# 30 of 72 conditioning chunks summed on VectorE with features on partitions, in place of TensorE products, copies and transposes

**Profile.** The page is one execution under the profiler, slowest core; times in us unless marked ns, Lnnn a source line. Parts: engine busy times, 40 slices in busy tenths (PEclk is TensorE's granted clock), DMA queues, the critical chain, the costliest instruction groups (busy, mean ns, idle before and its releaser), DMA issues.

```text
span 1875.3 us, 34682 instructions
## 1 busy us (share of the span) xinstructions
PE 1758.4 (94%) x14792; PEld 1515.0 (81%) x14792; DVE 852.4 (45%) x1703; ACT 747.0 (40%) x1316; POOL 499.1 (27%) x268
## 2 busy tenths in 40 slices
PE   4998998998799999899999899999999989999998
PEld 2778997887679999687788667888888776689998
DVE  1856226675353333534587724222222356744333
ACT  3553522333245465422545334212212344754443
POOL 0245322122024434114233112222222211124443
PEclk8998999999899999999999999999999999999999
DMA  8543345432365545323221232323222336045553
GB/s 326 210 161 115 113 157 194 146 114 92 135 252 180 186 176 179 136 70 134 79 73 41 91 125 107 128 90 112 99 103 96 124 129 254 17 158 183 183 187 123
DMA packets 36583, 261.61 MB, mean 140 GB/s; under 512 B 4048, under 2 KB 4176, under 8 KB 6224
## 3 DMA queue, kind: packets, MB, share of 16 engines
q1 hardware_dynamic: 36432, 259.40, 38.0%
HBM read 258.34 MB, written 1.05 MB: 138 GB/s over the span
## 4 chain that ended last, share of the span: by engine, by line
PE 84%; DVE 7%; ACT 3%; DMA 3%; issue 2%; POOL 1%; SPq 0%; DVEq 0%; ACTq 0%
PE ps L908 20%; PE ps L910 19%; PE ps L909 19%; PE ps L959 3%; PE ps L935 2%; DMA raw<-in_mod 1%; PE ps L925 1%; PE ps L927 1%; PE ps L926 1%; PE ps L1275 1%; PE ps L1263 1%; DVE h_lo L2244 1%; PE ps L967 1%; ACT wh L1644 1%; PE ps L1281 1%
## 5 line engine op out<-in xcount | busy, mean ns | idle before, releaser
L783 POOL TENSOR_TENSOR wl<-raw,wh 128x1024 fp32r<-128x1024 f32 (+1 forms) x179 | 426.6, 2384 | 1126.8 <-ACT wh L1644 1126.8
L908 PE MATMUL ps<-h_hi,wh 128*128 128x256 f32 (+1 forms) x1696 | 547.3, 323 | 6.2 <-POOL wl L783 5.2
L909 PE MATMUL ps<-h_lo,wh 128*128 128x256 f32 (+1 forms) x1696 | 542.4, 320 | 0.0
L910 PE MATMUL ps<-h_hi,wl 128*128 128x256 f32 (+1 forms) x1696 | 542.2, 320 | 0.0
L1644 ACT ACTIVATE wh<-raw 128x1024 fp32r<-128x1024 f32 (+1 forms) x330 | 342.2, 1040 | 407.1 <-PE ps L910 306.9
L908 PEld LDWEIGHTS ps<-h_hi,wh 128*128 128x128 f32 x1696 | 324.3, 191 | 33.2 <-POOL wl L783 6.6
L910 PEld LDWEIGHTS ps<-h_hi,wl 128*128 128x128 f32 x1696 | 324.3, 191 | 22.7
L909 PEld LDWEIGHTS ps<-h_lo,wh 128*128 128x128 f32 x1696 | 324.5, 191 | 22.1
L2185 DVE TENSOR_TENSOR wl<-raw,wh 128x1024 fp32r<-128x1024 f32 (+1 forms) x151 | 189.2, 1253 | 251.3 <-ACT wh L1644 250.9
L908 PE MATMUL ps<-gh,wh 128*128 128x256 f32 (+1 forms) x528 | 169.2, 320 | 0.0
L909 PE MATMUL ps<-gl,wh 128*128 128x256 f32 (+1 forms) x528 | 168.1, 318 | 0.0
(11 more groups left out here) (437 smaller groups left out, 2600.5 us busy)
## 6 DMA issues: line engine op xcount, KB each, us to landing
raw<-in_mod SPq DMA_DIRECT2D x72, 1024.0 KB, 5.1
raw<-in_ffn_in SPq DMA_DIRECT2D x66, 1024.0 KB, 4.8
raw<-in_ffn_out SPq DMA_DIRECT2D x24, 1024.0 KB, 4.8
raw<-in_w_in SPq DMA_DIRECT2D x16, 1024.0 KB, 4.9
raw<-in_w_gate SPq DMA_DIRECT2D x12, 1024.0 KB, 4.8
raw<-in_w_ab SPq DMA_DIRECT2D x12, 1024.0 KB, 4.8
raw<-in_ffn_out SPq DMA_DIRECT2D x12, 768.0 KB, 4.3
raw<-in_w_at SPq DMA_DIRECT2D x5, 1024.0 KB, 5.2
```

The source lines that it names most:

```text
L783: nc.gpsimd.tensor_tensor(wl[e % SPLIT][:, 0:entries[e]["words"]], part(e), wh[e % SPLIT][:, 0:entries[e]["words"]].bitcast(F32), ALU.subt ...
L908: nc.tensor.matmul(b[:, cols], wh[e % SPLIT][:, w], xh(k), start=(k == 0), stop=False)
L909: nc.tensor.matmul(b[:, cols], wh[e % SPLIT][:, w], xl(k), start=False, stop=False)
L910: ins = nc.tensor.matmul(b[:, cols], wl[e % SPLIT][:, w], xh(k), start=False, stop=(k == nk - 1))
```

**Starting point.**

- median of 3 runs: 1874.7 us
- the profiled execution's own time: 1877.16 us
- its span in the profile: 1875.3 us
- TensorE (PE) busy: 1758.4 us, 94%
- VectorE (DVE) busy: 852.4 us, 45%
- ScalarE (ACT) / GpSimd (POOL) busy: 747.0 us, 40% / 499.1 us, 27%
- shares of the chain that ended last: PE 84%, DVE 7%, ACT 3%, DMA 3%
- DMA, mean over the span: 140 GB/s (327 GB/s from 0 to 46.7 us)

**Reference program.**

```python
mod = jax.nn.silu(c) @ w_mod[layer] + b_mod[layer]            # 1024 x 6144
sh1, sc1, g1, sh2, sc2, g2 = jnp.split(mod[:, None, :], 6, axis=-1)
mod_c = jax.nn.silu(c_ctx) @ w_mod[layer] + b_mod[layer]
h = modulate(x, norm1_g[layer], sh1, sc1)                     # rmsnorm * (1 + scale) + shift
hc = modulate(xc, norm1_g[layer], csh1, csc1)
...
x = x + g1 * mix
x = x + g2 * swiglu(modulate(x, norm2_g[layer], sh2, sc2), w_ffn_in[layer], w_ffn_out[layer])
# second block: two layers with ada_w, ada_b in the same way (retention/mLSTM mixer, then window attention)
```

**Patch.** 42 chunks stay on TensorE: the first 10 of layer 0, all 24 of layer 1 and the first 8 of layer 2. The other 30 (14 of layer 0, 16 of layer 2, latent only) are laid out on the host with features on partitions, and the conditioning vector is loaded spread over all 128 partitions (`cond`, 0.5 MB, three times) and put through SiLU by ScalarE. VectorE multiplies the chunk by it and sums along the row with one `tensor_tensor_reduce` of 128 x 1024 for each 128 features, two for each chunk; the bias is the start value. Such a chunk takes a place in the same ring of three and is released when its two sums are done. The places: 2 ahead of the gates, 1 behind each of the 8 gate chunks, 4 in the first network (behind chunks 1, 3, 5, 7), 16 in the second (behind chunks 1 to 16). The 42 that stay keep the old places in order, except that five of the six between the input projection's chunks and the four ahead of the first delta-rule step are gone; so the old places from the second network on fall empty.

```diff
-MODS = 3 * 24
+MOD_IDS = tuple(range(10)) + tuple(range(24, 56))
+MODS = len(MOD_IDS)
+ROW_IDS = tuple(range(10, 24)) + tuple(range(56, 72))
+ROWS_G, ROWS_0 = 10, 14
...
+def row_chunk(nm, j):
+    return {"0": {1: 10, 3: 11, 5: 12, 7: 13}, "1": {j: 13 + j for j in range(1, 17)}}.get(nm, {}).get(j)
...                                                  # make_plan
+    def rows_mod(i):
+        chunk("rmod", i)
+        chunks[-1]["rows"] = i
...
         split("w_in", j, [("qkv", 2 * j), ("qkv", 2 * j + 1)])
-        mod()
+        if j == 2:
+            mod()
...
+    rows_mod(0)
+    rows_mod(1)
     add("gt", 0)
...
             split("w_gate", 4 * b + j, [(gate, 2 * j), (gate, 2 * j + 1)])
+            rows_mod(2 + 4 * b + j)
...
-        if s == 0:
-            mod(4)
-        else:
+        if s > 0:
...                                                  # SyncE
+                if old["name"] == "rmod":
+                    summed(sp, old["i"])
...                                                  # VectorE
+        def row_sums(i):
+            lay, c = ROW_IDS[i] // 24, ROW_IDS[i] % 24
+            which = 2 if i >= ROWS_0 else int(i >= ROWS_G)
+            n = rmod_at[i]
+            dve.wait_ge(sem("cond_ready"), which + 1)
+            chunk_landed(dve, n)
+            for e in range(2):
+                w = raw[n % RAW][:, D * e:D * e + D]
+                o = 2 * c + e
+                V.tensor_tensor_reduce(w, w, cond[which][:], 1.0, S("bmod")[:, 48 * lay + o:48 * lay + o + 1],
+                                       ALU.mult, ALU.add, mods[:, lay, o, 0:1]).then_inc(sem("row_sums"), 1)
...
-        def gates(gate):
+        def gates(gate, first):
             for m in range(KD):
                 ahead(gate, m)
+                if m % 2:
+                    row_sums(first + m // 2)
...                                                  # VectorE, ffn
                         ahead("fa" + nm, j)
                         ahead("fb" + nm, j)
+                        if row_chunk(nm, j) is not None:
+                            row_sums(row_chunk(nm, j))
                         evacuated(dve, "fa" + nm, j)
...
-                        mod(sprinkled(nm, j))
```

More of the change, by code:

```diff
@@ L80 @@
                     ("keep_f", P), ("keep_b", P), ("pos_f", P), ("pos_b", P), ("pair", 4 * P), ("pairx", 4 * P), ("hot", 40)))
-def sprinkled(nm, j):
-    return {"1": (4, 10, 18), "2": (2,)}.get(nm, ()).count(j)
+def row_chunk(nm, j):
+    return {"0": {1: 10, 3: 11, 5: 12, 7: 13}, "1": {j: 13 + j for j in range(1, 17)}}.get(nm, {}).get(j)
 RETENTION_NORM = ((), (("rss", 0),), (("rss", 1), ("rsp", 0), ("rss", 2)), (("rsp", 1), ("rss", 3), ("rsp", 2)))
@@ L188, in ffn @@
                     spread(early)
-                mod(sprinkled(name, j))
+                if row_chunk(name, j) is not None:
+                    rows_mod(row_chunk(name, j))
             for mp in range(KD // 2):
@@ L528, in build @@
     oacc = sb("oacc", [P, 4, L], a2 + 7168)
+    cond = (sb("cond0", [P, D], a2 + 8192), sb("cond1", [P, D], arena + 15360), sb("cond2", [P, D], arena + 15360))
     GRb = sb("GRb", [P, 2, 4, CH], arena + 9216)
@@ L643, in chunk_landed, with summed @@
         eng.wait_ge(landed[n % RAW], 16 * (n // RAW + 1))
+    rmod_at = [n for n, ch in enumerate(chunks) if ch["name"] == "rmod"]
+    def summed(eng, i):
+        eng.wait_ge(sem("row_sums"), 2 * i + 2)
     def entry_split(eng, e):
@@ L757, in _ @@
                     sp.wait_ge(psum_full, old["last"] + 1)
+                if old["name"] == "rmod":
+                    summed(sp, old["i"])
                 for e in old["entries"]:
                     entry_split(sp, e)
+            if (ch["name"], ch["i"]) == ("w_in", 8):
+                sp.dma_start(cond[0][:], dram["cond"][0]).then_inc(sem("cond_in"), 16)
+            if (ch["name"], ch["i"]) == ("rmod", ROWS_G):
+                full(sp, "ydn", KD - 1)
+                sp.dma_start(cond[1][:], dram["cond"][0]).then_inc(sem("cond_in"), 16)
+            if (ch["name"], ch["i"]) == ("rmod", ROWS_0):
+                full(sp, "abo", KD - 1)
+                sp.dma_start(cond[2][:], dram["cond"][1]).then_inc(sem("cond_in"), 16)
             src = dram[ch["name"]][ch["i"]]
@@ L957, in mod_one @@
                     j = k % 4
-                    o = SMALL["cvec"][0] + 16 * min(n // 24, 1) + 2 * k
+                    o = SMALL["cvec"][0] + 16 * min(MOD_IDS[n] // 24, 1) + 2 * k
                     ins = nc.tensor.matmul(b[32 * j:32 * j + 32, 0:256], small[:, o:o + 32],
@@ L1098, in _ @@
         hdense_pair([("qkv", 0), ("qkv", 1)], "a1")
-        mod()
         for m in range(2, 12):
             hdense(("qkv", m), LAT if 4 <= m < 8 else ALL)
-            if m % 2:
+            if m == 5:
                 mod()
@@ L1654, in mod, with condition @@
                     free(A(modrow[:, n % 2, :], bank("modrow", n)[:, 0:256], ACT.Copy), "modrow", n)
+        def condition(i):
+            act.wait_ge(sem("cond_in"), 16 * (i + 1))
+            A(cond[i][:], cond[i][:], ACT.Silu).then_inc(sem("cond_ready"), 1)
         def square(name, k, nm_res, dst=sqh):
@@ L1724, in ffn @@
                         ahead("fb" + nm, j)
-                        mod(sprinkled(nm, j))
+                        if j == 0 and nm in "01":
+                            condition(1 + int(nm))
                     if j > k0:
@@ L1774, in _ @@
                   ACT.Silu).then_inc(sem("conv_done"), 1)
-            if m < 12 and m % 2:
+            if m == 5:
                 mod()
@@ L1800, in _ @@
                     free(A(zsave[:, i, :], bank("z", i)[:, 0:L], ACT.Silu), "z", i)
+                    if i == 3:
+                        condition(0)
                 elif what == "scc":
@@ L2198, in mod @@
                     full(dve, "modcol", n)
-                    lay, c = n // 24, n % 24
+                    lay, c = MOD_IDS[n] // 24, MOD_IDS[n] % 24
                     o = 48 * lay + 2 * c
@@ L2212, in mod @@
                                                     ALU.add, ALU.mult))
+        def row_sums(i):
[9 more added lines that the diff above has]
+                                       ALU.mult, ALU.add, mods[:, lay, o, 0:1]).then_inc(sem("row_sums"), 1)
+            if c == 19:
+                summed(dve, i)
+                k = 2 * lay + 1
+                link(V.scalar_tensor_tensor(coef[:, k, :, 0], mods[:, lay, 32:40, 0], 1.0,
+                                            S("gain")[:, 8 * k:8 * k + 8], ALU.add, ALU.mult))
         def inverse(name):
@@ L2272, in ffn @@
                                         gh[:, i - k0, c0:T].bitcast(F32), ALU.subtract).then_inc(sem("g_split" + nm), 1)
+                if nm == "0":
+                    summed(dve, ROWS_0 - 1)
                 for m in range(KD):
@@ L2369, in _ @@
         ahead("g1", 0)
+        row_sums(0)
+        row_sums(1)
         dve.wait_ge(sem("eG"), 1)
@@ L2373, in _ @@
                              tiny[:, 64:96].rearrange("p (c x) -> p c x", c=NC), GT[:, :, 64:72], ALU.mult))
-        def gates(gate):
+        def gates(gate, first):
             for m in range(KD):
                 ahead(gate, m)
-        gates("g1")
+                if m % 2:
+                    row_sums(first + m // 2)
+        gates("g1", 2)
         for m in range(KD):
@@ L2383, in _ @@
             free(V.tensor_tensor(merged[:, m, :], bank("ysc", m)[:, 0:L], gate0[:, m, :], ALU.mult), "ysc", m)
-        gates("g2")
+        gates("g2", 6)
         for m in range(KD):
@@ L2555, in _ @@
         mod(2)
+        summed(dve, ROWS_G - 1)
         for m in range(KD):
@@ L2913, in _ @@
                      "ao", w_)
+        summed(dve, len(ROW_IDS) - 1)
         project("ato", 2, (LT,))
@@ L2939, in _tiles, with _rows @@
         n // 256, P, 2 * k)
+def _rows(w):
+    k, n = w.shape
+    return np.ascontiguousarray(w.T.reshape(n // 256, 2, P, k).transpose(0, 2, 1, 3)).reshape(n // 256, P, 2 * k)
 def _tokens(x):
@@ L3082, in ffn_in @@
         return _tiles(w.reshape(D, 2, KF, P).transpose(0, 2, 1, 3).reshape(D, 2 * FF))
+    w_mod = (a["w_mod"][0], a["ada_w_2"][0], a["ada_w_2"][1])
     arrays = {
@@ L3086, in layout @@
         "x": _tokens(a["x"][0]), "ctx": _tokens(a["ctx"][0]), "ctx_2": _tokens(a["ctx_2"][0]),
-        "mod": np.concatenate([_chunks(w, 256) for w in (a["w_mod"][0], a["ada_w_2"][0], a["ada_w_2"][1])]),
+        "mod": np.concatenate([_chunks(w, 256) for w in w_mod])[list(MOD_IDS)],
+        "rmod": np.concatenate([_rows(w) for w in w_mod])[list(ROW_IDS)],
+        "cond": np.stack([np.broadcast_to(a[k][0], (P, D)) for k in ("c", "c_2")]),
         "w_in": _tiles(w_in_cols), "w_ba": _chunks(ba, P), "w_mg": _chunks(mg, P),
```

**Effect.** The edit cost 1.9% of the run time.

The change made the kernel slower: 1910.38 us (median of 4 runs, 1907.69 to 1911.88) against 1874.52 us before; the ratio is 1.0186, 95% interval 1.0168 to 1.0204. The profiled execution spans 1910.1 us, against 1875.3 us before.

A forecast was written before the change was run, and what follows sets the result against it. The prediction took TensorE to bound nearly every stage touched; 31 us gained less 27 us lost in the gates and two networks left 4 us gained, so 1870 us, within 1850 to 1889.

The forecast's parts named there:

- The gain: Stages where TensorE loses thirty conditioning chunks: 41 us less TensorE work, of which 31 us was counted as gained.
- the query projection and the attention together: Chunks leaving TensorE there: six from the query projection gain 8 us, three from the attention gain 3 us.
- the first delta-rule step: Four chunks ahead of it leave TensorE and free perhaps 5 us, as a conditioning load ends a 7.76 us chain piece.
- The mechanism in the gates: Gates: a chunk's load waits for sums standing behind the previous chunk's split; a turn about 11 us, TensorE needs 5.8 us.
- the starving in both gates: TensorE starves about 5 us at four or five chunks and 2 us at the output chunks: 22 us for both gates.
- Layer 0's network: First network, with a row chunk after every second weight chunk: loses 4 us.
- Layer 1's network: Second network: three chunks leaving TensorE gain 4 us; with 11 us for each chunk it loses about 1 us.
- The strongest way to slower: Gates starve at every chunk, and the norms' and first step's slots were only filler: 1888 us; chance of slower 0.36.
- the norms and the first step: Nine chunks around three norms, mostly filling waits for VectorE, gain 4 us; four ahead of the first delta-rule step perhaps 5 us.
- the sum of 31 less 27 us: Whole kernel: 31 us gained on TensorE less 27 us lost in gates and networks, 4 us gained.

**Why the prediction was wrong.**

The main cause of the loss: each row chunk kept its buffer in the ring of three until VectorE had summed it, and VectorE did that only behind the split of the next weights. Weight loads then ran one at a time, one in 11.78 us in the gates, where TensorE needs 5.8 us for what one brings. With only the position of the sums in VectorE's order changed, the kernel took 1868.8 us instead of 1910.4. With the sums kept in place but their chunks taken out of the ring it took 1845.75 us, so VectorE's own time was not the cause. With the chunks loaded, but released on landing and not summed, it took 1854.5 us, so bytes and slots cost about 8.7 us.

1. **The gain was right.** The forecast summed 31 us for the stages where TensorE loses its conditioning chunks; the six stretches that gain measured 31.3 us, and the kernel whose row chunks are not loaded is 31.1 us faster than the one before. The single terms were less exact, and that the total agrees so closely is in part luck: the query projection and the attention together were put at 11 us, with some more from their norm, and that stretch gave 14.1 us; the first delta-rule step was put at 5 us, and its stretch gave 2.8 us.

2. **The mechanism in the gates was right, its turn too, its price was not.** The forecast was a turn of about 11 us for a gate chunk (a load, two roundings, a split, two sums); the chain shows 11.78 us. Most of the difference is VectorE's split, which takes 2.16 us there instead of 1.23, as it begins while GpSimd splits the other tile. The forecast put the starving in both gates at 22 us; TensorE's waits there come to 19.9 us for splits and 2.0 us at the output products. But the gates lost 32.7 us. The missing part is TensorE's clock: its busy time in the two gates went from 73.71 to 84.59 us for the same 515 products, at a granted clock of 1.00 before and 0.89 after (view by windows, kernel before, then after):

```profile
216.93:290.64 73.71, 73.71 (x515) 70.39 (x514) 18.60 (x29) 22.29 (x33) 14.32 (x6) 1.00 0.40 143
```

```profile
226.59:333.01 106.42, 84.59 (x515) 79.92 (x514) 41.97 (x62) 21.74 (x33) 14.09 (x6) 0.89 0.46 178
```

   The clock falls in each of the five waits for splits in the gates, or just behind it, and returns late (kernel after: from the last microsecond of the first wait to the end of the second, the products behind the second, the output products):

```profile
243.30:256.10 12.80, 8.30 (x48) 8.10 (x48) 5.55 (x6) 2.99 (x5) 3.32 (x2) 0.75 0.43 165
256.20:259.50 3.30, 3.30 (x16) 3.30 (x17) 3.30 (x4) 0.00 (x0) 0.00 (x0) 0.54 0.00 0
...
263.70:278.70 15.00, 14.06 (x66) 12.43 (x67) 2.97 (x7) 2.48 (x3) 2.36 (x1) 1.00 0.53 214
```

   Behind the second wait the clock is 0.54, close to the lower of its two levels (1.2 of 2.4 GHz), and a product of 256 columns takes 0.21 us instead of 0.12. The Trainium skill describes this in "TensorE: Matmul & The Clock Gate", under HAM oscillation: a loop whose load outlasts its products starts each turn on a throttled array. This trace agrees, with 0.54 behind the wait and 1.00 in the output products that follow: behind four of the five waits the products take 0.21 us from the first ones on, and behind the fifth (310.5 us) from 311.2 us on. No term of the forecast held it, and it cost 14.1 us from the projection to the gates' end and 6.5 us in layer 0's network, about 20 of the 66 us lost.

3. **A wait was missed altogether: ahead of the gates.** The forecast saw only TensorE starve inside the gates. But ScalarE works its list in order as well. It rounds three gate tiles ahead before it copies the inputs of the Fourier transform, and the third tile's load stood behind the sums of the first two row chunks. TensorE waited 11.3 us for that copy, and the stretch up to the gates lost 16.9 us (55.4 instead of 38.6 us).

4. **Layer 0's network was put at 4 us and lost 16.6.** The ring was read as a matter of buffers alone. SyncE also issues in order: the next row chunk's load waits for the sums, and the weight load behind it, whose own buffer was free from 607.1 us on, waits with it until 609.96 and then shares the DMA with it. The chain of the kernel after:

```profile
608.30 1.20 DVE raw L2254
609.53 0.33 SPq L789
609.96 8.20 DMA raw<-in_ffn_in
618.18 1.07 ACT wh L1668
619.31 2.37 POOL wl L811
621.72 0.58 PE ps L936
```

   The load takes 8.20 us instead of 4.8, and the products behind it run at the low clock again (10.1 us of idle time, 6.5 us of slower products). With the sums ahead of the splits the same network lost 1.0 us.

5. **Layer 1's network was right:** TensorE needs about 11 us for two tiles of 512 columns there, nearly as long as the turn of 11.7 us; it was busy for all of the 200 us from 1255 to 1455 us, and the stretch came out 4.1 us shorter. With the row chunks of layer 2 alone the kernel took 1865.1 us, faster than before.

6. **The strongest way to slower was priced too low.** It was put at 1888 us without a working. If each of the eight gate chunks counts, the forecast's own prices, 5 us a chunk, 2 us at the output products and 5 us in the networks make 47 us lost, against 22 us gained (31 less the 9 us of the norms and the first step): about 1900 us. The upper bound of 1889 us lay below that.

So the sum of 31 less 27 us should have been 31.3 less 66.2 us. The step that failed was the price of the late release: counted as idle time of TensorE alone, without the clock behind each gap and without the lists of the other engines that stand behind the same buffer. What stays open is how much of the 14.3 us between the better order (1868.8 us) and the run without sums (1854.5 us) is the time of the sums within the turn and how much the wait of ScalarE that remained (8.0 us for the same copy). The traces put 8.0 of the 14.3 us ahead of the gates (49.1 against 41.1 us, where the run without sums does not wait for that copy) and 2.9 us into the gates (82.0 against 79.2 us); no run tried the two apart.

**What to carry to other kernels.**

Work moved to an engine with idle time also moves the release of its buffers into that engine's order. Where a ring is shared, ask of each load which release it waits for and what stands ahead of that release. If it is the preparation of the load before, the loads come one at a time whatever the rates are, and that costs where a turn of load, preparation and release is longer than the consumer's time for it. Put a releasing operation ahead of the preparation that it would otherwise follow, and price each new gap on TensorE with the slow products behind it.

**What the runs showed of the hardware.**

- A reduction of 128 x 1024 in fp32 takes VectorE 1.27 us, but up to 3.43 us if it begins while GpSimd splits weights. With the sums ahead of the splits, in the view in order of time (VectorE, then GpSimd):

```profile
226.52 1.27 DVE L2254 CUSTOM_DVE_ANT_0 raw<-raw,cond,small 128x1024 f32<-128x1024 f32 x1
...
227.72 3.42 DVE L2254 CUSTOM_DVE_ANT_0 raw<-raw,cond,small 128x1024 f32<-128x1024 f32 x1
```

```profile
226.94 3.12 POOL L811 TENSOR_TENSOR wl<-raw,wh 128x1024 fp32r<-128x1024 f32 x1 [19.74 <-ACT wh L1668]
```

  The second reduction ends at 231.14, 1.08 us behind the end of GpSimd's split (230.06), as though it had waited for it; the split itself took 3.12 instead of 2.35 us. The first reduction, already under way when the split began, took its usual 1.27 us. The kernel after the change has the same pair at 640.32 us (3.38 and 3.01 us), and there VectorE's own splits of that shape do the same: in the view in order of time 14 of them begin 0.9 to 2.0 us into a split by GpSimd, and all 14 end 1.08 to 1.09 us behind its end. Which resource the two engines share these runs don't show.
- A 1 MB load that runs alone lands in 4.8 us. In the kernel before, two such gate loads (195.07 us and the next) moved at 387 to 462 GB/s in the middle slices (0.55 us each); after the change two loads issued 0.4 us apart moved at 401 to 455 GB/s (236 to 243 us, slices of 1.35 us). The Trainium skill, in "DMA: Bandwidth & Descriptors" under Specifications, gives 435 GB/s as the ceiling on the SBUF side and about 358 GB/s as a core's share of HBM; with one core at work the bursts here stand near the first and above the second (the slices are short, so single values over 435 may be their rounding).
